# First input block, first weights and four projection groups of the attention moved into the FFN run in front

### Which function is being tuned?

```python
def macaron_layer(x, mixer, ...):
    x = x + FFN_HALF * rmsnorm(swiglu(rmsnorm(x, ffn1_pre_g), ffn1_w_in, ffn1_w_out), ffn1_post_g)
    x = x + rmsnorm(mixer(rmsnorm(x, mix_pre_g)), mix_post_g)
    x = x + FFN_HALF * rmsnorm(swiglu(rmsnorm(x, ffn2_pre_g), ffn2_w_in, ffn2_w_out), ffn2_post_g)
    return x

def swiglu(x, w_in, w_out):                    # D_FF = 2816
    gate, up = jnp.split(x @ w_in, 2, axis=-1)
    return (jax.nn.silu(gate) * up) @ w_out
```

```python
q, k, v = jnp.split(h @ w_qkv, 3, axis=-1)
# for blocks of 128 queries, over the keys up to the block's end
z = einsum(q, k) * scale
log_1m = where(mask, log_sigmoid(-z), 0)
between = cumsum(log_1m, reverse=True) - log_1m
out = where(mask, exp(log_sigmoid(z) + between), 0) @ v
# then out @ w_out
```

### Which lines change?

The last job of the FFN run makes the norm of XT's first 512 tokens for the attention as background of its second half's gate/up tiles, and writes the scaled block into HTQ. GpSimd issues the first three weight loads (for `pv`, `pk`, `pq`) beside tiles 5, 7 and 9. HTQ and WS are moved to the front of the attention's SBUF area, where HTQ and the first slots lie over the FFN's input buffer of even jobs, which the last job (5) does not use. TensorE runs the first four groups (`pv`, `pv`, `pk`, `pq`) into PSUM banks 0 to 3 at the end of the FFN run, ahead of the barrier. Their evictions and stores, and all other weight loads, stay behind the barrier. The extra norm shifts the numbers, and so the buffers, of later norms.

```diff
-def ffn_order(k, ffns):
+def ffn_order(k, ffns, ahead):
...
+    def next_input():
+        for tb in range(ahead):
+            n = k.norm("hnext", (jobs[-1], tb))
+            k.NEXT_N[(jobs[-1], tb)] = n
+            yield from stats(n, "next", (jobs[-1], tb), True)
+            yield ("hnext", n, jobs[-1], tb, 0)
+            yield None
+            yield ("hnext", n, jobs[-1], tb, 1)
...
+            if g == 1 and idx + 1 == len(jobs):
+                bg.add(next_input(), 1)
             for jj in range(11):
+                if g == 1 and idx + 1 == len(jobs) and jj in (5, 7, 9):
+                    out.append(("ldnext", ji, (jj - 5) // 2))
...
 def pool_ffn(k, order):
     for st in order:
+        if st[0] == "ldnext" and st[2] < len(k.FIRST_LOADS.get(st[1], [])):
+            k.pool.wait_ge(*k.s("upm")(up_index(st[1] - 1, 1, 10, 1)))
+            pool_load(k, k.FIRST_LOADS[st[1]][st[2]])
...
+            elif of == "next":
+                act.wait_ge(*k.s("xadd")((ji - 1, sb, 3)))
+                act_square_halves(k, n, k.XT[:, :, sb * 512:(sb + 1) * 512])
...
+        elif st[0] == "hnext":
+            _, n, ji, tb, half = st
+            dst, gain = k.NEXT_HT[ji][tb]
+            dve.wait_ge(*k.s("rstd")(n))
+            dve.wait_ge(*k.s("xadd")((ji - 1, tb, 3)))
+            dve.wait_ge(*k.s("upm")(up_index(ji - 1, 1, 10, 1)))
+            for kc in range(4 * half, 4 * half + 4):
+                v = nc.vector.scalar_tensor_tensor(out=dst[:, kc, :], in0=k.XT[:, kc, tb * 512:(tb + 1) * 512],
+                                                   scalar=k.gains[:, gain, kc:kc + 1], in1=k.RSTD[n % 2][:, :],
+                                                   op0=ALU.mult, op1=ALU.mult)
+            if half == 1:
+                v.then_inc(*k.s("hnext").inc((ji, tb)))
...
-    x0 = x_input(0, empty, "act")
+    k.HT_N[0] = "first"
...
-    out = [st for group in x0 + hts[0] + first[:12] for st in group]
+    out = [st for group in first[:12] for st in group]
...
+    k.FIRST = out[:4]
+    for b, st in enumerate(k.FIRST):
+        k.BANK[st] = (b, None)
...
+    k.FIRST_LOADS[5] = merged[:3]
...
         if st[0] == "ldw":
...
+            if st not in k.FIRST_LOADS[5]:
+                pool_load(k, st)
...
 def home_attn(k, t):
+    k.HTQ = t("HTQ", [128, 8, 512], BF16)
+    k.WS = t("WS", [128, NSLOT * 1024], BF16)
     k.KB = [t("KB", [128, SEQ], BF16) for _ in range(2)]
...
     pe_ffn(k, o["f12"])
+    pe_mixer1(k, k.FIRST)
     k.barrier(pe)
-    pe_mixer1(k, o["mix1"])
+    pe_mixer1(k, [st for st in o["mix1"] if st not in k.FIRST])
```

More of the change, by code:

```diff
@@ L1024, in mixer1_order @@
         take(True)
+    k.FIRST = out[:4]
+    for b, st in enumerate(k.FIRST):
+        k.BANK[st] = (b, None)
     bank, held = {b: (-1, None) for b in (5, 6, 7)}, {}
     for pos, st in enumerate(out):
+        if st in k.FIRST:
+            continue
         key = None
@@ L1132, in sp_mixer1, with pool_load @@
                               in_=k.XT[:, dc, g * 512:(g + 1) * 512]).then_inc(*k.s("out").inc("all", 16))
+def pool_load(k, st):
+    pool, nc = k.pool, k.nc
+    _, key, freed = st
+    t, slot, end = k.TILE[key]
+    for name, done in freed:
+        pool.wait_ge(*k.s("t_" + name)(done))
+    src = {"pv": lambda: k.wv_d[key[2]], "pk": lambda: k.wk_d[key[2]], "pq": lambda: k.wq_d[key[2]],
+           "oproj": lambda: k.wo1_d[key[2]], "gate": lambda: k.wgate_d[key[2]], "up": lambda: k.wup_d[key[2]],
+           "down": lambda: k.wdown_d[key[2]][:, DOWN3[key[3]][0] * 128:DOWN3[key[3]][1] * 128]}[key[0]]()
+    size = (DOWN3[key[3]][1] - DOWN3[key[3]][0]) * 128 if key[0] == "down" else (end - slot) * 1024
+    nc.gpsimd.dma_start(out=k.WS[:, slot * 1024:slot * 1024 + size], in_=src).then_inc(*k.s(f"ws{slot}").inc(t, 16))
 def pool_mixer1(k, order):
@@ L1203, in pe_mixer1 @@
             bank = ring(st)
-            pe.wait_ge(*k.s("aht")(k.HT_N[g]))
+            pe.wait_ge(*(k.s("aht")(k.HT_N[g]) if g > 0 else k.s("hnext")((5, 0))))
             for tt in range(2):
@@ L1214, in pe_mixer1 @@
             ht = k.HTF if kind in ("gate", "up") else k.HTQ
-            if kind in ("gate", "pk"):
+            if kind == "pk" and st[1] == 0:
+                pe.wait_ge(*k.s("hnext")((5, 0)))
+            elif kind in ("gate", "pk"):
                 pe.wait_ge(*k.s("aht")((k.HF_N if kind == "gate" else k.HT_N)[st[1]]))
@@ L1463, in home_attn @@
     k.VST = [t("VST", [128, 2, 256], BF16) for _ in range(2)]
-    k.HTQ = t("HTQ", [128, 8, 512], BF16)
     k.HTF = t("HTF", [128, 8, 512], BF16)
     k.OTQ = t("OTQ", [128, 8, 512], BF16)
-    k.WS = t("WS", [128, NSLOT * 1024], BF16)
     k.E = [t("E", [128, 2, 512]) for _ in range(2)]
@@ L2006, in __init__ @@
         self.TILE, self.HT_FREE, self.HT_N, self.HF_N = {}, {}, {}, {}
-        self.SUMMED = set()
+        self.SUMMED, self.NEXT_N, self.FIRST_LOADS = set(), {}, {}
         self.n_tiles = self.n_down = self.n_wout = 0
@@ L2098, in home @@
     k.norm_home = {"ffn": ffn_norm, "in": in_norm, "out": out_norm}
+    k.NEXT_HT = {5: [(k.HTQ, k.GMIX[1])]}
 class Carve:
@@ L2313, in build @@
         home(k)
-        o = {"f0": ffn_order(k, (0,)), "lru": lru_order(k), "rwkv": rwkv_order(k),
-             "out0": outproj_order(k, 0), "f12": ffn_order(k, (1, 2)), "mix1": mixer1_order(k)}
+        o = {"f0": ffn_order(k, (0,), 0), "lru": lru_order(k), "rwkv": rwkv_order(k),
+             "out0": outproj_order(k, 0), "f12": ffn_order(k, (1, 2), 1), "mix1": mixer1_order(k)}
         dve_program(k, o)
```

### What did one profiled run look like?

One profiled execution on the slowest core, in us unless ns is written; L12 is line 12 of the kernel. 1 busy time (PEld: TensorE's weight loads), 2 busy tenths in 40 slices (PEclk: granted clock), 3 DMA queues, 4 the chain that ended last, 5 costly groups with the idle time before them and its releaser, 6 DMA issues.

```text
span 3746.1 us, 62985 instructions; the slowest of 8 cores (3731.8 to 3746.1 us)
## 1 busy us (share of the span) xinstructions
PE 3173.5 (85%) x22206; PEld 1479.9 (40%) x22528; DVE 1814.3 (48%) x2794; ACT 1792.9 (48%) x2289; POOL 734.2 (20%) x955
## 2 busy tenths in 40 slices
PE   6999976577775699999999996788887898788877
PEld 2444432355554244444444443333333333333233
DVE  2134169576674423333434233563467457755632
ACT  2213138566653413232332223656567877889821
POOL 0001023334441001000000011321332122211212
PEclk9999987777876899999999997989989998999879
DMA  6556561000004145455454556566744565345357
GB/s 141 76 76 122 77 126 26 10 3 3 3 4 110 20 63 80 72 76 82 72 82 71 77 85 114 106 115 108 114 108 90 101 105 110 68 93 88 68 87 130
DMA packets 153377, 296.23 MB, mean 79 GB/s; under 512 B 33136, under 2 KB 52080, under 8 KB 153072
## 3 DMA queue, kind: packets, MB, share of 16 engines
q0 software_dynamic: 93472, 220.77, 39.7%
q1 hardware_dynamic: 59600, 71.41, 6.3%
HBM read 483.48 MB, written 29.36 MB: 137 GB/s over the span
## 4 chain that ended last, share of the span: by engine, by line
PE 72%; DVE 9%; issue 8%; ACT 7%; DMA 2%; POOL 1%; DVEq 0%; SPq 0%; ACTq 0%; another core or an unknown queue 0%; POOLq 0%
PE ps L315 12%; PE ps L320 12%; PE ps L336 11%; PE ps L1218 10%; PE ps L1235 4%; PE ps L1266 3%; PE ps L1642 3%; PE ps L1269 2%; PE ps L1249 2%; PE ps L1674 2%; PE ps L1286 2%; ACT ATT L1340 2%; PE ps L1208 2%; PE ps L1226 1%; PE ps L803 1%
## 5 line engine op out<-in xcount | busy, mean ns | idle before, releaser
L409 DVE TENSOR_TENSOR ACTT<-SG,ps 128x512 bf16<-128x512 f32 x264 | 181.4, 687 | 765.3 <-PE ps L320 706.8
L370 ACT ACTIVATE SG<-ps 128x512 f32<-128x512 f32 x264 | 157.5, 597 | 779.6 <-PE ps L315 765.8
L315 PE MATMUL ps<-HT,WIN 128*128 128x512 bf16 x2070 | 497.9, 381 | 9.1 <-DVE HT L396 6.9
L320 PE MATMUL ps<-HT,WIN 128*128 128x512 bf16 x2070 | 495.8, 379 | 2.3
L336 PE MATMUL ps<-ACTT,WOUT 128*128 128x512 bf16 x2071 | 459.9, 379 | 2.2
L1340 ACT ACTIVATE ATT<-ps 128x1024 bf16<-128x1024 f32 (+1 forms) x288 | 281.0, 976 | 238.8 <-PE ps L1269 231.8
L1218 PE MATMUL ps<-HTF,WS 128*128 128x512 bf16 x1383 | 320.1, 382 | 27.3 <-ACT SG L1314 16.4
L1322 ACT ACTIVATE E<-ps 128x1024 f32<-128x1024 f32 (+1 forms) x288 | 280.9, 975 | 119.5 <-PE ps L1255 86.7
L1447 DVE TENSOR_TENSOR ACC<-ACC,SP 128x1024 f32<-128x1024 f32 (+2 forms) x224 | 256.8, 1146 | 126.7 <-ACT SP L1332 125.5
L315 PEld LDWEIGHTS ps<-HT,WIN 128*128 128x128 bf16 x2112 | 207.3, 98 | 258.9 <-issue 11.9
L320 PEld LDWEIGHTS ps<-HT,WIN 128*128 128x128 bf16 x2112 | 207.0, 98 | 250.0 <-issue 1.4
(11 more groups left out here) (264 smaller groups left out, 4556.1 us busy)
## 6 DMA issues: line engine op xcount, KB each, us to landing
WIN<-l_ffn_w_in POOLq DMA_DIRECT2D x132, 512.0 KB, 6.0
WOUT<-l_ffn_w_out POOLq DMA_DIRECT2D x112, 352.0 KB, 6.1
WS<-l_ffn_w_gate POOLq DMA_DIRECT2D x88, 256.0 KB, 4.8
WS<-l_ffn_w_up POOLq DMA_DIRECT2D x88, 256.0 KB, 4.8
WS<-l_ffn_w_down POOLq DMA_DIRECT2D x64, 256.0 KB, 4.5
XT<-xT SPq DMA_DIRECT2D x32, 256.0 KB, 13.1
xt_spill<-XT SPq DMA_DIRECT2D x32, 256.0 KB, 3.4
XT<-xt_spill SPq DMA_DIRECT2D x32, 256.0 KB, 6.5
```

What stands on the lines that cost most here:

```text
L315: m = mm(k.PS[i % 2][:, :], lhsT=win[:, kc, 0:128], rhs=ht[:, kc, cols], start=(kc == 0), stop=(kc == 7))
L320: m = mm(k.PS[2 + i % 2][:, :], lhsT=win[:, kc, 128:256], rhs=ht[:, kc, cols], start=(kc == 0), stop=(kc == 7))
```

### How fast was the old version?

| what | value |
|---|---|
| time, median of 3 (lowest to highest) | 3744.99 us (3743.44 to 4060.43) |
| time of the profiled execution | 3747.22 us |
| its span, slowest core (all cores) | 3746.1 us (3731.8 to 3746.1) |
| granted TensorE clock, mean, slowest core | 0.916 |
| busy: TensorE, VectorE, ScalarE, GpSimd | 85%, 48%, 48%, 20% |
| chain that ended last | TensorE 72%, VectorE 9%, issue 8%, ScalarE 7%, DMA 2% |

### What happened to the run time?

New time over old: 0.9966, so close to no change.

| | before | after |
|---|---|---|
| lowest time of eight executions | 3740.87 us | 3724.32 us |
| time of the profiled execution | 3747.22 us | 3724.32 us |
| its span, slowest core (all cores) | 3746.1 us (3731.8 to 3746.1) | 3723.1 us (3711.7 to 3723.1) |
| granted TensorE clock, mean, slowest core | 0.916 | 0.920 |

The kernel is faster by a third of a percent: the ratio is 0.9966, with a 95% interval of 0.9951 to 0.9980. The others have a mean of 3743.1 us before and 3730.2 us after, 12.8 us less.

The account below looks back on a forecast made before the run. TensorE was taken to bound the FFN run, a chain through norm, projections, store and load the boundary; 15 us saved and 1 paid gave 3730 us, between 3721 and 3740, with 0.98 for within 2%.

Parts of the forecast that it names:

- Scores 15 us earlier: Behind the barrier: with input block and four groups moved ahead, first scores come near 2282, 15 us earlier.
- this term of 43 us from barrier to scores: At the boundary before the change: barrier at 2254.2 to first score product at 2297.5, taking 43 us.
- The store and the load in series: Left behind the barrier: evictions 3 us, store issues 3 to 4, query store 9.6, query load 11 to 12.3.
- The store term: Behind the barrier: the query store takes 9.6 us, in series with the query load.
- a delay by this burst as its rival: Behind the barrier: weight burst delays first stores and loads by over 10 us; with up-phase loss 3747 us; no own chance.
- Four groups in idle time "cost nothing": Before the barrier: four projection groups, about 7 us at full clock, fit into TensorE's 12 us idle time.
- The fifth group's weights: Issued behind the barrier, landing after 9.6 us at the median, the first sooner; the fifth group starts near 2262.
- just in time: Behind the barrier: TensorE's eight remaining groups, 18 us with weight waits, end near 2280, scores near 2282.
- One us for the input block in the up phase: In the FFN's last up phase: other engines have room for the input block, so 1 us is charged.
- The named rival, 5 us lost there: Last job's up phase loses 5 us to VectorE's eight scalings; with the burst delay 3747 us; no own chance.
- "Everything behind depends on data alone and shifts with it": After the first scores: all later work moves earlier with them, so the 15 us saved stay.

Follow-up runs that it names:

- the shifted stream: Six small GpSimd mask instructions, into a tile nobody reads, added at the end of the FFN run to the whole change; profiled execution 3727.45 us.

### Why was the prediction right on the time, and where its steps missed?

**The main cause.** Behind the barrier, scaling the first quarter's input and fetching its first weights no longer stand in front of the projections. Measured from the barrier to the end of the second head pair, as a mean of eight cores, the change takes off 15.5 us (71.3 to 55.8). The kernel with the input block alone moved has 7.9 of them (63.4), with the first three weight loads as well 12.7 (58.6), and the four projection groups add the last 2.8, which is about what two executions with the same start differ by (2.6). In the time the input block alone can't be told from the whole change: its ratio to the kernel before is 0.9964 (0.9949 to 0.9979), that of the whole change 0.9966 (0.9951 to 0.9980). The mean span of the cores over several executions fell by 11.1 us with the input block alone and by 14.8 us with the whole change (3735.6 to 3724.5 and 3720.8). One reason that the difference is no larger is a loss of 3.6 us that comes with the moved loads, far behind the barrier (told below).

**The time.** Forecast were 3730 us, and the executions after have a mean of 3730.2, 12.8 us less than before. The mechanism held: the input and the first weights went off the chain behind the barrier. That the figure agrees to 0.2 us is luck, as errors of several us in the steps cancel.

**Scores 15 us earlier.** The forecast put the first scores 28 us behind the barrier, and the mean is 28.5. The gain to that point is not 15 us but 11.1, because the forecast took the distance before from the slowest core alone. That core had 42.3 us; the eight have 34.6 to 44.1, mean 39.6. The step that failed is this term of 43 us from barrier to scores.

**The store and the load in series.** The forecast summed 3 us of evictions, 3 to 4 us of issues, 9.6 us for a store and 11 to 12.3 us for a load. The sizes were wrong. The query store was issued at 3.4 us instead of 6 to 7, took 15.6 us to land instead of 9.6, and the scores came 9.4 us behind the load's issue instead of 12 (means of eight cores). The errors cancel. The store term is the one that was most wrong: the forecast took it from stores of the kernel before, which are issued at 20 to 25 us, when the first six weight loads have landed and the next are issued one by one, while now the first stores follow six weight loads of 1.75 MB issued from 0.4 to 3.1 us. The forecast named a delay by this burst as its rival, at over 10 us; the store took 6 us more than its term. With three of the six loads put in front of the barrier the query store took 12.4 us, and from the first key store's issue to the query load's it took 13.6 us instead of 16.6. The Trainium skill's page "Trainium Kernel Development and Optimization", section Key Constraints, says that DMAs issued from different engines run on the same 16 DMA engines and interleave. The traces agree: SyncE's first key store took 14.4 us to land right behind GpSimd's six loads, 13.1 us when three of these had been made before the barrier, and 8.1 us in the kernel before, where these six had landed.

**Four groups in idle time "cost nothing".** True, and they also bring little, which the forecast did not ask. They took 7.1 us of TensorE's idle time before the barrier. With the groups put back behind the barrier the first key store was issued at 7.4 us instead of 2.5, but the query load at 20.9 instead of 19.1, the scores at 30.7 instead of 28.5, and from the barrier to the end it took 1467.4 us instead of 1466.1. The query store, issued 5.8 us earlier with the groups ahead of the barrier, landed only 1.8 us earlier (19.0 against 20.9): the earlier store waits among the weight loads. The differences at the scores and at the end are no larger than what two executions with the same start differ by at the second head pair's end (2.6 us).

**The fifth group's weights.** Forecast were about 8 us behind the barrier for the fifth group and 26 for the last; the means are 5.5 and 23.0. So TensorE was not "just in time" but some 5 us early, and waited for the query load. With these weights loaded before the barrier as well, the scores came at 26.3 us and the second head pair ended 1.6 us earlier, which is within the scatter: of the long wait of 12.4 us for them on the slowest core, little was on the path.

**One us for the input block in the up phase.** Measured 0.21 us, the shift of the next gate tile by the one extra statistic. VectorE's eight scalings and ScalarE's squares delayed no matmul, with TensorE busy 77 of 77 us, and the whole FFN run up to the barrier took 939.3 us instead of 940.1. The named rival, 5 us lost there, did not come.

**"Everything behind depends on data alone and shifts with it".** This step failed in both directions, and the errors cancel here too. The gain grows from 11.1 us at the first scores to 15.5 at the second head pair's end. At the end of the third quarter of the attention it is 16.3 (862.4 to 846.1), after the next head pair 12.6 (915.5 to 902.9), and at the last instruction 16.4. The 3.6 us are lost to a late weight load of GpSimd, a TensorE wait of 1.8 us for its square, and the low clock behind it. GpSimd stands still for about 3 us before its 221st load behind the barrier in every kernel; with three loads moved ahead of the barrier that is another load than before (the 490th of the program instead of the 487th), and one that TensorE's next work hangs on. So this loss goes with moving the three loads, and is not scatter. With none moved or with six moved the head pair took 52.9 and 53.2 us, as before (53.2); in the kernels with three moved it took 54.5 to 56.8. Then 2.9 us are regained in the third and fourth head pairs of that quarter, where the kernel before takes 115.3 us and the one after 112.4, with a granted clock over that stretch of 0.94 and 0.98 on core 4. All five kernels with the input block moved take 112.4 us there; why is not shown.

**From cores to the time.** In the profiled executions the mean of the eight spans fell by 18.1 us (3736.6 to 3718.5), more than the 12.8 us of the time. 16.4 of these lie behind the barrier. The profiled execution of the kernel after is its fastest one; over all executions the mean span fell by 14.8 us.

### What carries over to other kernels?

Moving work out of the gap behind a barrier pays by what it takes off the chain to the first real result, not by how much of an idle engine it fills: 7 us of matmuls in idle time gave 1 to 3 us here, within the scatter, and a norm and three loads gave 12.7. Where the first results go through DRAM and back, count the loads that are issued just before them: a store that took 8.5 us before took 15.6 us behind six loads. Moving loads ahead of the barrier also changed which later load met a stall of the issuing engine, and that took back 3.6 us here. Take the distance that is to be shortened from all cores and at a milestone that everything passes, as the slowest core's first scores were 2.7 us off the mean, and even the mean gain there was 11.1 us, against 15.5 at the end of the second head pair.

### What did the runs show of the hardware?

- GpSimd had single stalls of about 3 us with no wait that the profile shows. One of them, of 2.9 to 3.3 us, stands before the 221st load behind the barrier in all six kernels and on all eight cores: it stayed when six other instructions were put ahead, and fell on another load when three or six loads were moved ahead of the barrier. When TensorE needed what came next, the stall and the low clock after it cost a head pair 3.6 us. The Trainium skill's page "Runtime: NRT & Kernel Launch", section Instruction fetch mechanics, says that a sequencer fetches its instructions in blocks through a DMA queue of its own, at a cost that is mostly hidden; whether these stalls are such fetches, no run here shows. On core 4 the records of instruction queues have two packets in the stall of the whole change (at 3106.7 and 3107.5 us), but none in that of the kernel with six instructions added (3098.6 to 3101.7 us), so a fetch that moves data during the stall is not common to both.
- After an idle time of 12.4 us TensorE ran eight matmuls of 512 columns at 0.43 us each, the lower of its two levels, and then at 0.22 us. An idle time of 1.8 us in the last quarter was followed by a value group of 2.80 us instead of 1.91, one of 1.5 us in the kernel with the shifted stream was not. The Trainium skill's page "TensorE: Matmul & The Clock Gate", section Wait — 56ns, not 53.3ns?, gives 426.7 and 215.7 ns for back-to-back matmuls of 512 columns at 1.2 and 2.4 GHz; by these figures the trace agrees.
- The same start, with six instructions of no effect added on an idle engine, ended the second head pair 2.6 us later in the mean of eight cores. So a stage that hangs on DMA round trips scattered by that much here even in such a mean.
- A store of 128 KB from SyncE's queue took 14.4 to 15.6 us to land when it was issued right behind six weight loads of 1.75 MB on GpSimd's queue, and 8.1 to 8.5 us in the kernel before, where those loads had landed and the next were issued one by one (first key and query store, means of eight cores).
